# Gated DeltaNet mixer in slots: third projection unit ahead of the q and k column sums, decay exponents behind the last inverse update

## The edit

In TensorE's list, `pe_kk` is split: k k^T stays first in the slot and no longer waits for `act_grow`; k^T q and the transposes (`pe_kq`) come behind the first `r0` matmuls and wait for it there. Unit n + 2 moves ahead of `q` of level 5, `x` and the column sums of q and k, which are issued in two halves, one on each side of `uv` of level 5. E moves from ahead of `q` of level 6 to behind `uv` of level 6, and G behind unit n + 3. ScalarE copies unit n + 2 ahead of `x`, does the logarithm and exponential of the sums behind `x`, and `act_D` and `act_grow` each come later in its list. VectorE scales q and k at the end of its slot, and the taps of unit n + 1 move forward. The copy of a unit gets a wait for the SiLU of the same buffer.

```diff
--- before.py
+++ after.py
@@ -291,7 +291,6 @@
         def pe_kk(pe, p):
             b = p // 2
             pe.wait_ge(j_qk, 4 * (b + 1))
-            pe.wait_ge(a_gr, p + 1)
             if p:
                 pe.wait_ge(d_q, 6 * p)
             for cb in range(2):
@@ -299,6 +298,9 @@
                     o = (2 * cb + ki) * 128
                     i = pe.matmul(psum[:, 2, o:o + 128], lhsT=k_of(p, cb, ki), rhs=k_of(p, cb, ki), start=True, stop=True)
             i.then_inc(p_kk, 1)
+
+        def pe_kq(pe, p):
+            pe.wait_ge(a_gr, p + 1)
             for cb in range(2):
                 for ki in range(2):
                     o = (2 * cb + ki) * 128
@@ -398,15 +400,16 @@
             if cb:
                 i.then_inc(o_on, 1)
 
-        def pe_ones_qk(pe, k, prep):
-            pe.wait_ge(j_sq, k + 1)
-            if k >= 4:
-                pe.wait_ge(o_ln, k - 3)
-            elif prep:
-                pe.wait_ge(d_kdec, k - 1)
-            for e in range(2):
-                i = pe.matmul(bank(6 + e), lhsT=onesF[:], rhs=sq[:, e, :], start=True, stop=True)
-            i.then_inc(j_on, 1)
+        def pe_ones_qk(pe, k, e, prep):
+            if e == 0:
+                pe.wait_ge(j_sq, k + 1)
+                if k >= 4:
+                    pe.wait_ge(o_ln, k - 3)
+                elif prep:
+                    pe.wait_ge(d_kdec, k - 1)
+            i = pe.matmul(bank(6 + e), lhsT=onesF[:], rhs=sq[:, e, :], start=True, stop=True)
+            if e:
+                i.then_inc(j_on, 1)
 
         def pe_E(pe, p):
             if p == 0:
@@ -454,6 +457,9 @@
                 pe_kk(pe, p)
             if rec:
                 pe_r0(pe, s, 0)
+            if prep:
+                pe_kq(pe, p)
+            if rec:
                 pe_z(pe, s, 0)
                 pe_z(pe, s, 1)
                 pe_x(pe, s, 0)
@@ -495,33 +501,34 @@
                 pe_r0(pe, s, 1)
             if prep:
                 pe_uv(pe, p, 4)
+            if un:
+                pe_unit(pe, n + 2, 0)
+                pe_unit(pe, n + 2, 1)
+            if prep:
+                pe_q(pe, p, 5)
+            if rec:
+                pe_x(pe, s, 1)
             if qn:
-                pe_ones_qk(pe, k - 1, prep)
-            if prep:
-                pe_q(pe, p, 5)
-            if rec:
-                pe_x(pe, s, 1)
-            if un:
-                pe_unit(pe, n + 2, 0)
+                pe_ones_qk(pe, k - 1, 0, prep)
             if prep:
                 pe_uv(pe, p, 5)
-            if un:
-                pe_unit(pe, n + 2, 1)
+            if qn:
+                pe_ones_qk(pe, k - 1, 1, prep)
             if rec:
                 pe_S(pe, s, 1)
+            if prep:
+                pe_q(pe, p, 6)
+            if rec:
+                pe_o(pe, s, 1)
+            if prep:
+                pe_uv(pe, p, 6)
             if dec:
                 pe_E(pe, e)
-            if prep:
-                pe_q(pe, p, 6)
-            if rec:
-                pe_o(pe, s, 1)
-            if prep:
-                pe_uv(pe, p, 6)
+            if un:
+                pe_unit(pe, n + 3, 0)
+                pe_unit(pe, n + 3, 1)
             if dec:
                 pe_G(pe, e)
-            if un:
-                pe_unit(pe, n + 3, 0)
-                pe_unit(pe, n + 3, 1)
 
         def pe_yout_tile(pe, l, t):
             b0 = (t % 2) * 2
@@ -645,6 +652,8 @@
             j = col(q, r) // 128
             act.wait_ge(j_mm, n + 1)
             act.wait_ge(j_halo[e // 2], n // 4 + 1)
+            if n >= 4:
+                act.wait_ge(j_si, n - 3)
             act.activation(out=craw[:, e, 3:515], in_=bank(n % 2), func=AF.Copy)
             act.activation(out=t1[:, e, :], in_=bank(n % 2), func=AF.Copy, scale=gcw[:, 3, j:j + 1]).then_inc(j_cp, 1)
 
@@ -756,21 +765,21 @@
                 act_cp(act, n + 1)
             if rec:
                 act_r0(act, s, 1)
+            if un:
+                act_cp(act, n + 2)
+            if rec:
+                act_x(act, s, 1)
             if qn:
                 act_qkn(act, k - 1)
-            if rec:
-                act_x(act, s, 1)
-            if un:
-                act_cp(act, n + 2)
-            if dec:
-                act_D(act, e)
             if rec:
                 act_sbf(act, s, 1)
                 act_o(act, s, 1)
             if dec:
+                act_D(act, e)
+            if un:
+                act_cp(act, n + 3)
+            if dec:
                 act_grow(act, e)
-            if un:
-                act_cp(act, n + 3)
 
         def act_post_sq(act, l, t):
             ssq, sdq, _ = rms[l]
@@ -1025,20 +1034,19 @@
                 dve_tap(dve, n + 1, 0)
             if prep:
                 dve_uv(dve, p, 5)
+            if un:
+                dve_tap(dve, n + 1, 1)
+            if rec:
+                dve_S(dve, s, 1)
+            if prep:
+                dve_q(dve, p, 6)
+            if un:
+                dve_tap(dve, n + 1, 2)
+            if prep:
+                dve_uv(dve, p, 6)
             if qn:
                 dve_qk(dve, k - 1, 0)
-            if rec:
-                dve_S(dve, s, 1)
-            if qn:
                 dve_qk(dve, k - 1, 1)
-            if prep:
-                dve_q(dve, p, 6)
-            if un:
-                dve_tap(dve, n + 1, 1)
-            if prep:
-                dve_uv(dve, p, 6)
-            if un:
-                dve_tap(dve, n + 1, 2)
 
         def dve_post(dve, l, t):
             _, sdq, rsq = rms[l]
```

More of the change, by code:

```diff
@@ L503, in pe_slot @@
                 pe_x(pe, s, 1)
-            if un:
-                pe_unit(pe, n + 2, 0)
+            if qn:
+                pe_ones_qk(pe, k - 1, 0, prep)
             if prep:
                 pe_uv(pe, p, 5)
-            if un:
-                pe_unit(pe, n + 2, 1)
+            if qn:
+                pe_ones_qk(pe, k - 1, 1, prep)
             if rec:
                 pe_S(pe, s, 1)
-            if dec:
-                pe_E(pe, e)
             if prep:
@@ L520, in pe_slot @@
             if dec:
-                pe_G(pe, e)
+                pe_E(pe, e)
             if un:
@@ L524, in pe_slot @@
                 pe_unit(pe, n + 3, 1)
+            if dec:
+                pe_G(pe, e)
         def pe_yout_tile(pe, l, t):
@@ L770, in act_slot @@
             if dec:
-                act_grow(act, e)
+                act_D(act, e)
             if un:
                 act_cp(act, n + 3)
+            if dec:
+                act_grow(act, e)
         def act_post_sq(act, l, t):
@@ L1027, in dve_slot @@
                 dve_uv(dve, p, 5)
-            if qn:
-                dve_qk(dve, k - 1, 0)
+            if un:
+                dve_tap(dve, n + 1, 1)
             if rec:
                 dve_S(dve, s, 1)
-            if qn:
-                dve_qk(dve, k - 1, 1)
             if prep:
@@ L1036, in dve_slot @@
             if un:
-                dve_tap(dve, n + 1, 1)
+                dve_tap(dve, n + 1, 2)
             if prep:
                 dve_uv(dve, p, 6)
-            if un:
-                dve_tap(dve, n + 1, 2)
+            if qn:
+                dve_qk(dve, k - 1, 0)
+                dve_qk(dve, k - 1, 1)
         def dve_post(dve, l, t):
```

## The program it belongs to

```python
def gated_deltanet_mixer(h, ...):                       # h: (8, 2048, 1024)
    qkv, z, b_logit, a_logit = split(h @ w_in)          # 4096 + 2048 + 16 + 16 columns
    qkv = silu(causal_depthwise_conv(qkv, conv_w))      # width 4
    q, k, v = split(qkv)
    q, k = l2_normalize(q), l2_normalize(k)             # 8 heads of 128, then repeated to 16
    ...
def chunked_gated_delta_rule(q, k, v, g, beta):         # chunks of 64
    decay  = exp(g_i - g_j) for j <= i
    a_mat  = strict_lower((beta * k) @ k.T * decay)
    u, w   = (I + a_mat)^-1 @ [beta * v, beta * k * exp(g)]
    qk     = lower(q @ k.T * decay)
    # per chunk: v_new = u - w S;  o = (q exp(g)) S + qk v_new
    #            S = S exp(g_last) + (k exp(g_last - g)).T v_new
    ...
```

## Where the time went without the edit

| | |
|---|---|
| Median of 3 runs | 1986.82 us (1986.14 to 1992.16) |
| Profiled execution, its own time | 1970.16 us |
| Span of its slowest core | 1968.6 us (cores 1945.5 to 1968.6) |
| Busy over the span | PE 1578.3 us (80%), DVE 1190.2 (60%), ACT 968.1 (49%), POOL 665.0 (34%) |
| Window 300 to 600 us (slots) | PE 247.93, DVE 253.54, ACT 221.75, POOL 132.24 us busy; PE clock 0.98 |
| `dve_AT` (L918), once in a slot, 32 times | first start 182.3 us, last 1179.7 us |
| Chain that ended last, shares | PE 55%, issue 14%, ACT 11%, DVE 10%, SPq 5% |

### Profiler output for the unedited kernel

One profiled execution on the slowest core, in us unless ns is written; L12 is line 12 of the kernel. 1 busy time (PEld: TensorE's weight loads), 2 busy tenths in 40 slices (PEclk: granted clock), 3 DMA queues, 4 the chain that ended last, 5 costly groups with the idle time before them and its releaser, 6 DMA issues.

```text
span 1968.6 us, 36761 instructions; the slowest of 8 cores (1945.5 to 1968.6 us)
## 1 busy us (share of the span) xinstructions
PE 1578.3 (80%) x13012; PEld 890.4 (45%) x13012; DVE 1190.2 (60%) x1483; ACT 968.1 (49%) x1455; POOL 665.0 (34%) x718
## 2 busy tenths in 40 slices
PE   0046788887878887888887776549999999999998
PEld 0033555555545454545555554224444444444443
DVE  1146888888888888888888853125434343344333
ACT  1157677777777777777767654224411111111111
POOL 8002135344444353443433343300043444433200
PEclk9988999999999999999999977779999999999999
DMA  4830004002022020220200070885233655443143
GB/s 57 119 79 1 2 7 49 13 12 28 12 28 34 7 34 7 34 28 12 33 7 12 7 140 12 193 133 172 96 31 35 65 54 49 51 41 44 47 157 118
DMA packets 186081, 101.34 MB, mean 51 GB/s; under 512 B 146480, under 2 KB 171056, under 8 KB 185904
## 3 DMA queue, kind: packets, MB, share of 16 engines
q0 software_dynamic: 121744, 37.82, 19.7%
q1 hardware_dynamic: 64160, 61.18, 10.8%
HBM read 111.63 MB, written 25.17 MB: 69 GB/s over the span
## 4 chain that ended last, share of the span: by engine, by line
PE 55%; issue 14%; ACT 11%; DVE 10%; SPq 5%; DMA 3%; DVEq 0%; ACTq 0%; POOL 0%; POOLq 0%
PE psum L569 23%; PE psum L543 9%; DVE g_t L894 4%; PE psum L444 4%; PE psum L287 4%; DMA xstream<-x 2%; PE psum L338 2%; PE psum L408 2%; SPq L1353 2%; ACT L706 2%; DVE g_Q L965 2%; ACT g_VU L712 2%; ACT g_ra L706 2%; PE psum L341 1%; PE psum L329 1%
## 5 line engine op out<-in xcount | busy, mean ns | idle before, releaser
L569 PE MATMUL psum<-hT,sc_w 128*128 128x512 bf16 x2048 | 445.4, 381 | 3.3 <-ACT hT L792 3.3
L894 DVE SCALAR_TENSOR_TENSOR g_t<-g_craw,gcw,g_t 128x512 f32<-128x512 f32 x384 | 309.3, 807 | 17.8 <-ACT g_t L649 9.3
L569 PEld LDWEIGHTS psum<-hT,sc_w 128*128 128x128 bf16 x2048 | 200.6, 98 | 247.3 <-issue 8.6
L287 PE MATMUL psum<-hT,g_w 128*128 128x512 bf16 x1024 | 256.2, 386 | 5.5 <-DVE g_VU L861 5.0
L543 PE MATMUL psum<-wo,yT 128*128 128x512 bf16 x1024 | 228.5, 385 | 21.0 <-DVE o_tmp L1050 21.0
L977 DVE TENSOR_TENSOR g_VU<-g_VU,psum 128x1024 bf16<-128x1024 bf16 x160 | 195.4, 1221 | 53.5 <-PE psum L341 52.9
L811 ACT COPY o_tmp<-psum 128x512 f32<-128x512 f32 x64 | 37.4, 585 | 371.9 <-PE psum L569 371.9
L543 PEld LDWEIGHTS psum<-wo,yT 128*128 128x128 bf16 x1024 | 100.9, 99 | 143.2 <-issue 28.8
L338 PE MATMUL psum<-g_VU,g_Q 128*128 128x64 bf16 x1536 | 78.0, 194 | 101.0 <-DVE g_Q L965 74.8
L1081 DVE TENSOR_TENSOR sc_cu<-psum,o_tmp 128x512 f32<-128x512 f32 x64 | 44.3, 692 | 177.6 <-ACT o_tmp L811 177.6
L965 DVE TENSOR_TENSOR g_Q<-psum,maskL 128x512 bf16<-128x512 f32 x160 | 110.2, 689 | 59.4 <-PE psum L329 56.1
(11 more groups left out here) (165 smaller groups left out, 2983.5 us busy)
## 6 DMA issues: line engine op xcount, KB each, us to landing
sc_w<-sc_w_in POOLq DMA_DIRECT2D x64, 256.0 KB, 10.9
xstream<-x SPq DMA_DIRECT2D x16, 512.0 KB, 6.8
g_w<-gdn_w_in POOLq DMA_DIRECT2D x32, 256.0 KB, 7.0
y_scratch<-g_y SPq DMA_DIRECT2D x32, 256.0 KB, 2.4
yT<-y_scratch SPq DMA_DIRECT2D x4, 2048.0 KB, 22.3
xt<-x SPq DMA_DIRECT2D x16, 512.0 KB, 4.5
x_scratch<-xt SPq DMA_DIRECT2D x16, 512.0 KB, 5.3
xt<-x_scratch SPq DMA_DIRECT2D x16, 512.0 KB, 3.5
```

The lines of the kernel that those rows point to most:

```text
L287: i = pe.matmul(bank(n % 2), lhsT=gw[:, r, kc, :], rhs=hT[:, kc, nb * 512:(nb + 1) * 512], start=(kc == 0), stop=(kc == 7))
L569: i = pe.matmul(bank(SCB[m % 2][ty]), lhsT=sw[(4 * j + ty) % NSW][:, kc, :], rhs=hT[:, kc, nb * 512:(nb + 1) * 512], start=(kc == 0), stop ...
L894: i = dve.scalar_tensor_tensor(out=t1[:, e, :], in0=craw[:, e, kk:kk + 512], scalar=gcw[:, kk, j:j + 1], in1=t1[:, e, :], op0=ALU.mult, op ...
```

## Expected

Latency between engines in the slots was taken to bound the kernel, with VectorE fullest. Per slot +0.1 to +0.3 at k k^T, +1.1 at the start, less 0.2 to 0.5 slack: about +0.9 us, 31 slots, 28 us, 2014 us (1968 to 2036).

## Timing with the edit

New time over old: 1.0262, so slower.

| | before | after |
|---|---|---|
| Median | 1986.48 us (4 runs) | 2043.87 us (4 runs) |
| Ratio after to before | | 1.0262, 95% interval 1.0212 to 1.0311 |
| Profiled execution, its own time | 1970.16 us | 2031.71 us |
| Span of its slowest core | 1968.6 us | 2030.1 us |
| First and last start of AT | 182.3 to 1179.7 us | 191.8 to 1242.2 us |

The change made the kernel slower, by 52 us in the ratio and 61.5 us in the two spans. Of the 61.5 us, 31 x (33.88 - 32.17) = 53 us lie in the slots, 9.5 us ahead of the first AT (3.7 of them because this core's first matmul behind the input's normalization began at 127.1 us and not at 123.4), and -0.9 us behind the last one.

The account below looks back on a forecast made before the run.

Parts of the forecast that it names:

- The mechanism: In the slots, latency between engines sets the time: VectorE idles where inputs come late; about +0.9 us a slot.
- The wait for the row decays: Start of slot: k^T q waits in TensorE's queue with z, x and the inverse's first product behind it, +1.1 us.
- slack: Deduction from the slot's summed delays: less 0.2 to 0.5 us.
- k k^T later by 0.1 to 0.3 us: End of slot: E, 1.3 us, before unit n + 3 gives back the earlier gain; k k^T +0.1 to +0.3 us.
- 1.0 us gained at levels 5 and 6: VectorE starts level 5 about 1.0 us earlier; scaling q and k last brings level 6 forward about 1.0 us.
- The slot that was read: Slot of the kernel before: VectorE lost 1.07 us before level 5 and 1.11 us before the next AT.
- The rest of the kernel untouched: Outside the slots: no change in time claimed.
- The rival: Slots: earlier AT hides the row decays' stall, 1.0 us gain at levels 5 and 6 stays; 1956 us; faster 0.24.

## Review

### Why the direction was right and the size was not

The prediction was slower by 28 us, 2014 us, with a range up to 2036; measured were 2044 us and a ratio of 1.0262, 52 us. The mechanism was the right one, the sum was too small by half: about 0.9 us a slot were forecast and 1.70 measured.

**The main cause is the exponents at the end of the slot.** E stands between the last inverse update and k k^T (1.31 us of matmuls), and k^T q waits for the row decays, with all of z, x and the inverse's first product behind it in TensorE's queue. In the kernel before with only these late exponents and the split of k k^T, a slot at full clock took 2.34 us more (34.45 against 32.11), and the kernel 2082 us, more than the whole change. With k^T q moved behind z and x in the changed kernel, level 2 came back to 10.15 us after AT (10.13 before, 11.16 after) and a slot at full clock to 32.83 us. The exponents are not all of it: with all of them put back, the rest of the change still cost 0.80 us a slot.

Point by point:

- *The wait for the row decays, forecast at +1.1 us a slot, less 0.2 to 0.5 us for slack.* The wait is there, and level 1 comes 1.49 us later. The slack is there as well, 0.46 us between levels 1 and 2, so 1.03 us are left at level 2 where the sum had 0.6 to 0.9. The path was right and the stall was sized 0.4 us too small.
- *k k^T later by 0.1 to 0.3 us, as E's 1.3 us less 1.0 us gained at levels 5 and 6.* **This is the term that failed.** E costs 1.30 us as forecast, but the gain is 0.61 us, so this end of the slot costs 0.69 us. The kernel with k^T q behind z and x, which has no stall at the head, has nearly the same: 0.72 us over before. Level 5 does start earlier in its slot (1.96 us instead of 2.95 after level 4's update), and its update gives all of it back, as forecast, because x in front of it waits for r0's copy: with that product put ahead of x it started at 24.02 instead of 25.66 us. The loss lies behind it. Two scalings went away from between this update and level 6, and of the kernel before these are their rows:

```profile
1013.08 1.46 DVE L907 SCALAR_TENSOR_TENSOR g_qkv<-g_s,g_sq 128x512 bf16<-128x512 f32 x1
...
1015.06 0.68 DVE L907 SCALAR_TENSOR_TENSOR g_qkv<-g_s,g_sq 128x512 bf16<-128x512 f32 x1
```

  The convolution tap that took the place of the first ran 1.40 us there instead of the 0.74 that taps take alone, as the first scaling had run 1.46 instead of 0.68. So only the second one's time was saved: from level 5's update to level 6 it is 3.07 us instead of 3.72, 0.65 saved and not 1.0.
- *The slot that was read.* It was 31.07 us long and lacked the second of its two state updates (`dve_S`), as one slot in eight does; usual ones are 32.11 us. That did no harm: in the next one, a usual slot from 987.35 us on, VectorE lost the same 1.07 us ahead of level 5 and 1.12 us ahead of the next AT.
- *The rest of the kernel untouched.* Wrong by about 5 us: from the end of the normalization to the first AT it takes 62.8 us instead of 58.2 (means of 8 cores). The cause is the new order of unit, sums and scaling: with that order as before and the exponents late it takes 56.0 us, with the new order and the exponents early 64.0.
- *The rival, that the new order of unit, sums and scaling pays and hides the stall.* It did not happen: k k^T without its wait did not let AT begin sooner (VectorE waits 1.04 us for it instead of 1.11, and AT comes 1.72 us a slot later), and the stall shows at level 1. Nor does the new order pay by itself. With all exponents put back the kernel took 2018 us and a slot 33.00 us, 0.8 over before: E, at its old place, now waits 1.15 us for the logarithm of the column sums, which come late, and k k^T waits 0.7 us in every second slot for the scaling. Neither of the two places tried for E is cheap with this order: put back with D alone it gives 0.3 us a slot of its 1.3. The costs of the parts don't add up: at full clock 2.34 us (exponents alone) and 0.79 (the rest alone, mean of its two kinds of slot) make 1.72 together. So what a part costs depends on what it is added to: the exponents 2.34 us on the kernel before, 0.93 on the rest of the change.
- *The clock.* The prediction had no term for it, and here none was needed: 4 of 25 slots of the changed kernel end 1.5 to 1.7 us longer at a granted clock of about 0.75 in their last stretch, while in the kernel before 9 of 26 slots had it fall ahead of level 5 and were 0.7 us longer on average. Over the eight cores that is about 0.25 us a slot after (34 of 208 slots) and 0.2 us before (62 of 208). In the experiments it was larger, and it hid what the moves were worth.

The falling clock was told apart from the queue order by a test: with level 5's product ahead of x, a slot at full clock was 1.2 us shorter, but 23 of 26 slots lost 1.5 to 1.7 us to the clock, and the kernel stayed at 2033 us. Six matmuls whose results nobody reads, put into the 1.69 us wait ahead, brought all 26 to full clock, the mean slot from 33.81 to 32.60 us, and the kernel to 2007 us. What stays open is why the changed kernel, with waits nearly as long (1.5 us there), fell to the low clock in few slots only.

### What to carry to other kernels

On an in-order queue the price of a late input is that of everything behind the instruction that needs it; taking k^T q out of the first group helps only if what stands between it and its input covers the wait. An operation that leaves one critical stretch lands in another: read a move where it arrives, price what takes its old place by the rows of that place, and ask which buffers (here banks 6 and 7, used in turn by sums, E, G and k^T q) make its old neighbours wait for it. When a slot is cut into short work and waits, look at the granted clock of each stretch, in the kernel before too, before a result is explained by the order.

### What the hardware showed that was not expected

- Added work made the kernel faster: 28 x 6 matmuls of 512 columns took 31 x 1.21 = 37.5 us off the slots and the ratio to before from 1.0261 to 1.0102, because TensorE kept its 2.4 GHz instead of falling to 1.2 GHz behind a slot's waits. Matmuls of 512 columns started 0.43 us apart at the lower level and 0.22 at the upper. In the slots read no single wait of TensorE ahead of a fall was longer than 2.0 us, and in the kernel before none was longer than 1.3. The Trainium skill, "TensorE: Matmul & The Clock Gate", section "A second HAM failure mode: psum-queue depth-cycling", describes a clock that swings as TensorE idles for short times between groups of matmuls. The traces agree: its granted clock went between 1.00 and 0.5 with waits of 0.3 to 2.0 us ahead of each fall.
- A tap of 128x512 in f32 on VectorE took 0.74 us alone and 1.40 us beside GpSimd's output product. Of the changed kernel's slowest core, from 270 to 1110 us, all 223 taps with no elementwise operation of two inputs on GpSimd beside them took 0.74 to 0.75 us, and the 25 beside its output product (L1227) 1.06 to 1.70 us:

```profile
1030.78 1.40 DVE L903 SCALAR_TENSOR_TENSOR g_t<-g_craw,gcw,g_t 128x512 f32<-128x512 f32 x1
```

```profile
1029.15 2.49 POOL L1227 TENSOR_TENSOR g_y<-g_ra,g_oa 128x512 bf16<-128x512 f32 x2
```

  The first row is of VectorE, the second of GpSimd (two instructions), both of the changed kernel: they overlap from 1030.78 to 1031.64. The Trainium skill, "GPSIMD Engine Reference", section "8. Key points", says that GpSimd shares its SBUF interfaces with VectorE and contends with its instructions of two SBUF inputs. These rows agree, but no run took GpSimd's product away to isolate it.
